# First loads in chains of three, slabs of 8, 8 and 6 hidden blocks, the last one run group by group, and one pool of nine buffers

## The chip, the cores and the metric

The kernel runs on all 8 cores of one Trainium2 chip, one launch, each core with one of the eight sequences of the batch. The cores share nothing. The metric is the device time in microseconds of the slowest core, the median over runs. TensorE is the matrix engine, VectorE, ScalarE and GpSimd are the three other engines (DVE, ACT and POOL in the rows), SyncE (SP) only issues transfers. There are two queues of transfers here: that of GpSimd (q0), which converts float32 to bfloat16 on the way and carries all large weights, and that of SyncE (q1).

## The reference

Four layers, for x of 2048 positions by 1024 channels per core:

```python
for l in range(4):
    proj = x @ w_in[l]                          # 1024 -> 2176 columns
    ya = gb * causal_conv3(gc * xa)             # 384 columns, depthwise
    yb = (trailing_mean(p, 2/4/8/16) - p) @ w_pool * pool_scale   # 256 columns
    yc = u * (w_spatial @ norm(gelu(v)) + b)    # 384 columns, chunks of 128 positions
    h = layer_norm(ALPHA * x + concat(ya, yb, yc) @ w_o[l])
    x = layer_norm(ALPHA * h + (silu(h @ Wg) * (h @ Wu)) @ Wd)    # hidden width 2816
```

Here u and v have gone through gelu. The hidden width is 22 blocks of 128.

## The kernel before

**Data.** X holds the residual stream in float32, 16 tiles (i) of 128 positions. XT holds it transposed in bfloat16. BIG has 8 blocks of 128 channels by 2048 positions in bfloat16: it holds the mixers' outputs (blocks 0 to 2 the convolution, 3 and 4 the pooling, 5 to 7 the spatial gate), and later the hidden blocks of a slab. Positions are worked in four groups (n) of 512, which are four tiles each. W is a pool of eight buffers of 128x2048 bfloat16 for every large weight.

**Stages of a layer.** `mixers` runs twice, over groups 0 and 1 and over groups 2 and 3, and loads its weights both times: two loads of w_v (v0, v1), seven of w_chunks (c0 to c6, two chunks of 128 columns each). `sgu_v` (L509) multiplies one tile by w_v and normalises it; `chunk_mm` (L494) is eight matmuls that make one chunk for one group. `pooled` takes three buffers of the pool T, `conv` two, `sgu_u` one of the pool E. `sgu_out` (L550, L556, L559) mixes over positions and multiplies by u. `project` (L651) multiplies by w_o and adds to X; `layer_norm` and `cast_transpose` then make XT anew. `ffn` goes over three slabs of hidden blocks, 6, 8 and 8. For a slab it first makes all hidden blocks (`gate_up`, L665, sixteen matmuls for one block and group), then multiplies by w_down for all 16 tiles (L700, two halves of 512 columns for each tile) and adds to X (`residual`, L476). In the last slab each tile's residual is followed by its layer norm (L461 to L470), and in the last layer by the store. After `project` the layer norms of tiles 8 to 15 are put off and run one at a time between the first blocks of slab 0 (`catch_up`).

**Start.** SyncE loads x, four tiles at once, then each further tile once the XT of four tiles before is made; the tile is cast on VectorE (L441), transposed on TensorE (L451) and copied by ScalarE (L455). GpSimd's queue takes v0, v1, c0 to c5 at once, until W is full. The small parameters of a layer (mask, w_spatial, BT, GSG, WC, PSC, four blocks of w_pool) come as loads of their own, and some of layer 1's have nothing that holds them back.

**Order.** Each operation is written down with its reads and writes. `Sched.order` then makes each engine's list: it plays the program with estimated durations and gives every engine, as it comes free, the operation that can start first, and of those the one with the lowest prio, mostly the order in the program. Pools give buffers in that play (with limits per class, such as at most two of E for U); on the chip a later user waits for the earlier one's last reader. GpSimd's computing and its weight loads stand in one list, in order: a load that waits for its buffer holds up what stands behind it. TensorE's eight accumulator banks P are a pool too, at most four for class F (`project`, `gate_up`, down).

## Time and profile before

| | |
|---|---|
| median of 3 runs | 2636.99 us (2636.37 to 2637.74) |
| the profiled execution | 2636.52 us |
| its span, slowest core (core 4) | 2634.7 us |
| spans of the eight cores | 2627.0 to 2634.7 us |
| mean granted TensorE clock of the cores | 0.993 to 0.995 |
| TensorE busy | 2565.3 us, 97% of the span |
| VectorE, ScalarE, GpSimd busy | 1314.1, 747.6, 406.8 us |

The span is the time from the first to the last instruction of one core. The execution's time is 1.8 us longer than that span. What TensorE did not use is 69.4 us of idle time; time at a lower clock counts as busy.

### The profile page before, as it was taken

To read this page: it belongs to the slowest core of one execution; us is meant where nothing else is said; L and a number is where in the kernel's file an instruction comes from. 1 tells how busy PE (TensorE), PEld (TensorE's weight loads), DVE (VectorE), ACT (ScalarE), POOL (GpSimd) and SP (SyncE) were. 2 spreads that over 40 slices of the span, in tenths; PEclk is the share of its full clock that TensorE was granted. 3 is DMA by queue.
4 is the path that set the end of the run, shared out by engine and by line. 5 is a ranking of instruction groups with operands and counts; after the bars stand their busy time and mean duration, and the time that the engine had idled before them with its cause. 6 is when DMAs were issued, how large, how long until landed. Compare 5 with 4: busy or idle time off the path is not lost.

```text
span 2634.7 us, 36696 instructions; the slowest of 8 cores (2627.0 to 2634.7 us)
## 1 busy us (share of the span) xinstructions
PE 2565.3 (97%) x12320; PEld 1176.5 (45%) x12320; DVE 1314.1 (50%) x2441; ACT 747.6 (28%) x1273; POOL 406.8 (15%) x673
## 2 busy tenths in 40 slices
PE   6999999999999999999999999999999999999997
PEld 3444444444444444444444444444444444444443
DVE  4767331314987632231687754222178774413229
ACT  3534101012653401101365340110146433010112
POOL 3421000000442100000144110000015411000001
PEclk9999999999999999999999999999999999999999
DMA  7644422032455523222254443322226534321303
GB/s 169 130 71 73 80 47 41 13 60 40 80 90 96 92 49 56 40 41 34 44 94 88 83 81 53 59 33 48 37 45 105 102 67 78 59 33 24 56 9 128
DMA packets 162933, 173.00 MB, mean 66 GB/s; under 512 B 126272, under 2 KB 128448, under 8 KB 162752
## 3 DMA queue, kind: packets, MB, share of 16 engines
q0 software_dynamic: 32960, 113.39, 25.7%
q1 hardware_dynamic: 129792, 57.28, 10.2%
q8 instruction: 103, 1.69, 0.3%
q14 instruction: 78, 0.64, 0.1%
HBM read 246.27 MB, written 8.39 MB: 97 GB/s over the span
## 4 chain that ended last, share of the span: by engine, by line
PE 92%; DVE 2%; issue 2%; POOL 2%; ACT 1%; DMA 1%; DVEq 0%; POOLq 0%; ACTq 0%; SPq 0%
PE P L665 46%; PE P L700 23%; PE P L494 13%; PE P L651 8%; PE P L509 2%; POOL SM L524 1%; DMA W<-w_v 1%; DVE X L465 0%; POOL T L604 0%; DVE T L591 0%; DMA X<-x 0%; POOL SM L523 0%; PE P L550 0%; ACT VN L537 0%; PE P L620 0%
## 5 line engine op out<-in xcount | busy, mean ns | idle before, releaser
L665 PE MATMUL P<-XT,W 128*128 128x512 bf16 x5632 | 1217.5, 379 | 0.0
L665 PEld LDWEIGHTS P<-XT,W 128*128 128x128 bf16 x5632 | 551.0, 98 | 664.5
L670 DVE TENSOR_TENSOR BIG<-P,E 128x512 bf16<-128x512 f32 x352 | 243.4, 691 | 870.7 <-PE P L665 852.8
L700 PE MATMUL P<-W,BIG 128*128 128x512 bf16 x2816 | 609.7, 379 | 0.0
L669 ACT ACTIVATE E<-P 128x512 f32<-128x512 f32 x352 | 209.9, 596 | 1287.4 <-PE P L665 1287.4
L476 DVE SCALAR_TENSOR_TENSOR X<-X,P 128x512 f32<-128x512 f32 x512 | 346.8, 686 | 277.8 <-PE P L700 234.5
L494 PE MATMUL P<-XT,W 128*128 128x512 bf16 x1792 | 413.7, 387 | 25.9 <-DVE T L618 5.6
L700 PEld LDWEIGHTS P<-W,BIG 128*128 128x128 bf16 x2816 | 275.5, 98 | 332.3
L494 PEld LDWEIGHTS P<-XT,W 128*128 128x128 bf16 x1792 | 175.3, 99 | 239.9 <-issue 45.0
L651 PE MATMUL P<-W,BIG 128*128 128x512 bf16 x1024 | 222.3, 379 | 0.0
L463 ACT ACTIVATE JUNK<-X,MVB 128x1024 bf16<-128x1024 f32 x128 | 146.4, 1144 | 114.3 <-DVE MVB L461 111.8
L470 DVE SCALAR_TENSOR_TENSOR X<-X,MVB,BBUF 128x1024 f32<-128x1024 f32 x128 | 164.0, 1281 | 18.4 <-POOL MVB L469 18.2
L469 POOL TENSOR_TENSOR MVB<-MVB,CNH 128x1 f32<-128x1 f32 x128 | 95.3, 747 | 483.3 <-DVE MVB L467 385.4
L465 DVE SCALAR_TENSOR_TENSOR X<-X,MVB,GBUF 128x1024 f32<-128x1024 f32 x128 | 164.1, 1285 | 10.6 <-ACT JUNK L463 10.1
L439 ACT ACTIVATE XB<-X 128x1024 bf16<-128x1024 f32 x112 | 118.1, 1054 | 164.9 <-DVE X L470 62.7
L396 POOL DMA_DIRECT2D W<-w_gu_t x88 | 47.0, 538 | 762.0 <-PE P L700 382.9
L651 PEld LDWEIGHTS P<-W,BIG 128*128 128x128 bf16 x1024 | 99.9, 98 | 120.4
L396 POOL DMA_DIRECT2D W<-w_dn_t x44 | 23.5, 538 | 529.3 <-PE P L665 486.8
L509 PE MATMUL P<-W,XT 128*128 128x384 bf16 x512 | 93.2, 335 | 11.1 <-DMA W<-w_v 6.7
L524 POOL TENSOR_TENSOR SM<-SM,CNH 128x6 f32<-128x6 f32 x64 | 93.7, 1465 | 6.0 <-POOL SM L523 0.4
L509 PEld LDWEIGHTS P<-W,XT 128*128 128x128 bf16 x512 | 50.5, 100 | 49.3 <-issue 15.0
L537 ACT ACTIVATE VN<-S,SM 128x64 bf16<-128x64 f32 x192 | 66.8, 427 | 5.1 <-DVE SM L532 5.0
(62 smaller groups left out, 964.5 us busy)
## 6 DMA issues: line engine op xcount, KB each, us to landing
W<-w_gu_t POOLq DMA_DIRECT2D x88, 512.0 KB, 6.7
W<-w_chunks POOLq DMA_DIRECT2D x56, 512.0 KB, 7.1
W<-w_dn_t POOLq DMA_DIRECT2D x44, 512.0 KB, 5.2
X<-x SPq DMA_DIRECT2D x16, 512.0 KB, 10.5
W<-w_o_t POOLq DMA_DIRECT2D x16, 512.0 KB, 7.5
out<-X SPq DMA_DIRECT2D x16, 512.0 KB, 2.6
W<-w_v POOLq DMA_DIRECT2D x16, 384.0 KB, 5.7
GBUF<-ln_g SPq DMA_DIRECT2D x8, 512.0 KB, 3.8
```

The lines of the kernel that those rows point to most:

```text
L463: S.add("act", lambda e: e.activation(out=xb.handle[:], in_=X[:, i, :], func=AF.Square, bias=s(2), scale=1.0, accum_out=s(3)), reads=[(mv, ...
L465: S.add("dve", lambda e: e.scalar_tensor_tensor(out=X[:, i, :], in0=X[:, i, :], scalar=s(2), in1=GBUF[:], op0=ALU.add, op1=ALU.mult), read ...
L470: S.add("dve", lambda e: e.scalar_tensor_tensor(out=X[:, i, :], in0=X[:, i, :], scalar=s(5), in1=BBUF[:], op0=ALU.mult, op1=ALU.add), read ...
L476: S.add("dve", lambda e: e.scalar_tensor_tensor(out=xs, in0=xs, scalar=ALPHA if alpha else 1.0, in1=pv.handle[:], op0=ALU.mult, op1=ALU.ad ...
L494: r = e.matmul(o.handle[:], lhsT=w[:, half, k, :], rhs=XT[:, k, n * 512:(n + 1) * 512], start=(k == 0), stop=(k == 7))
L509: r = e.matmul(pv.handle[:, 0:SW], lhsT=XT[:, k, i * 128:(i + 1) * 128], rhs=w[:, k % 4, :], start=(k == 0), stop=(k == 7))
L524: S.add("pool", lambda e: e.tensor_tensor(out=r(6), in0=r(5), in1=CNH[:, 0:6], op=ALU.pow), reads=[(sm, 5), sm, "CNH"], writes=[(sm, 6)], ...
L651: r = e.matmul(pv.handle[:], lhsT=BIG[:, k, i * 128:(i + 1) * 128], rhs=w[:, k % 2, nh * 512:(nh + 1) * 512], start=(k == 0), stop=(k == 7))
L665: r = e.matmul(o.handle[:], lhsT=wv[:, h, k, :], rhs=XT[:, k, n * 512:(n + 1) * 512], start=(k == 0), stop=(k == 7))
L669: S.add("act", lambda e: e.activation(out=t.handle[:], in_=pg.handle[:], func=AF.Silu), reads=[pg], writes=[t], dur=0.6, table="silu")
L670: S.add("dve", lambda e: e.tensor_tensor(out=BIG[:, ml, n * 512:(n + 1) * 512], in0=pu.handle[:], in1=t.handle[:], op=ALU.mult), reads=[pu ...
L700: r = e.matmul(pv.handle[:], lhsT=BIG[:, kk, i * 128:(i + 1) * 128], rhs=w[:, kk % 2, nh * 512:(nh + 1) * 512], start=(kk == 0), stop=(kk ...
```

## The change

The diff has five parts. (1) The first loads of layer 0, x tiles and weights of both queues together, get one written order; load k may be issued when load k-3 has landed. (2) GSG, WC and PSC become one load of 14 columns; the small loads of the next layer all wait for a cell of the slab stage, and the first gain and bias (GBUF, BBUF) for the XT of tile 12. (3) Every weight load must follow the one before it in the program's order (`heir`, `follow`). (4) The slabs are 8, 8 and 6 blocks; slab 0 has all eight gate weights resident and lets `catch_up` run after every second block; the last slab is worked group by group, with the down products of group n-1 after the blocks of group n, and two of its three down weights loaded into blocks 6 and 7 of BIG, which a slab of 6 leaves free. (5) The pools T (six of 528 columns) and E (three of 512) become one pool T of nine, with at most one for U and three for F.

```diff
-SLABS = ((0, 6), (6, 8), (14, 8))
+SLABS = ((0, 8), (8, 8), (16, 6))
@@ order
+            if op.heir is not None:
+                op.heir.npred -= 1
+                op.heir.ready = max(op.heir.ready, start + dur)
+                if op.heir.npred == 0:
+                    ready[op.heir.eng].append(op.heir)
@@ pools
+        for k in (6, 7):
+            S.pool(f"W{k}", [BIG[:, k, :]])
-        S.pool("T", [sb(f"T{p}", [128, 528]) for p in range(6)])
-        S.pool("E", [sb(f"E{p}", [128, 512]) for p in range(3)], {"U": 2, "F": 2})
+        S.pool("T", [sb(f"T{p}", [128, 528]) for p in range(9)], {"U": 1, "F": 3})
@@ load_small
-            sp_load(lambda: BT[:], b_sp_d[l], [("BT", j, h) for j in range(3) for h in range(2)], 196608)
-            sp_load(lambda: GSG[p][:], sgu_gT_d[l], [("GSG", p)])
-            sp_load(lambda: WC[p][:], w_convT_d[l], [("WC", p)])
-            sp_load(lambda: PSC[p][:], pscale_d[l], [("PSC", p)])
+            sp_load(lambda: BT[:], b_sp_d[l], [("BT", j, h) for j in range(3) for h in range(2)], 196608, reads=after)
+            sp_load(lambda: SMP[p][:], smallp_d[l], [("GSG", p), ("WC", p), ("PSC", p)], 7168, reads=after)
@@ ffn
+                if last:
+                    wd = [wload(w_dn_d[l, (m0 + kk) // 2], spare=(6, 7, None)[kk // 2]) for kk in range(0, nm, 2)]
+                if si != 1:
+                    for n in range(NG):
+                        for ml in range(nm):
+                            gate_up(ws[ml], ml, n)
+                            if si == 0 and n < 2 and ml % 2:
+                                catch_up([("BIG", ml - 1, 4 * n)])
+                        if last and n > 0:
+                            for t in range(4):
+                                down(wd, nm, 4 * n - 4 + t, si, after)
+                if not last:
+                    wd = [wload(w_dn_d[l, (m0 + kk) // 2]) for kk in range(0, nm, 2)]
+                for i in range(12 if last else 0, NT):
+                    down(wd, nm, i, si, after)
@@ first loads
+        order = "x0 v0 v1 x1 x2 x3 c0 c1 x4 x5 c2 x6 c3 x7 c4 c5 x8 c6 x9 x10 x11 x12 x13 x14 x15".split()
+        for k, what in enumerate(order):
+            kind, i = what[0], int(what[1:])
+            after, mark = [("LD", k - 3)] if k > 2 else [], [("LD", k)]
+            if kind == "x":
+                sp_load(lambda i=i: X[:, i, :], x_d[i * 128:(i + 1) * 128, :], [("X", i), ("X", i, 0), ("X", i, 1)] + mark, 786432, reads=after)
+                cast_transpose(i, "dve")
...
-            load_gb(l, 1)
+            load_gb(l, 1, [("XT", 12)] if li == 0 else ())
```

`down` is the old inner part of the tile loop, with the same matmuls, as a function.

## Rows read from the trace of the kernel before

**Rows 1.** Page, parts 1 and 5: busy time and costliest groups.

```profile
...
PE 2565.3 (97%) x12320; PEld 1176.5 (45%) x12320; DVE 1314.1 (50%) x2441; ACT 747.6 (28%) x1273; POOL 406.8 (15%) x673
...
L669 ACT ACTIVATE E<-P 128x512 f32<-128x512 f32 x352 | 209.9, 596 | 1287.4 <-PE P L665 1287.4
...
```

**Rows 2.** Windows of core 4, the columns in the first line.

```profile
...
core 4: us, PE busy (x) PEld busy (x) DVE busy (x) ACT busy (x) POOL busy (x), PEclk, DMA share, GB/s
0.00:231.80 231.80, 198.51 (x1064) 95.84 (x1065) 150.84 (x309) 96.97 (x174) 70.87 (x130) 0.96 0.57 112
...
687.70:821.60 133.90, 127.61 (x689) 60.44 (x688) 110.45 (x221) 71.50 (x144) 64.11 (x105) 0.99 0.63 103
...
2617.40:2634.70 17.30, 0.04 (x1) 0.00 (x0) 12.73 (x22) 3.73 (x6) 2.19 (x4) 0.65 0.37 152
...
```

**Rows 3.** TensorE timeline, first 50 us: start, us, instructions, idle before.

```profile
...
8.18 1.01 PE L451 MATMUL P<-ident_b,XB 128*128 128x128 bf16 x8 [8.18 <-DVE XB L441]
15.86 2.72 PE L509 MATMUL P<-W,XT 128*128 128x384 bf16 x8 [6.67 <-DMA W<-w_v]
...
41.22 3.57 PE L494 MATMUL P<-XT,W 128*128 128x512 bf16 x8 [5.56 <-DVE T L618]
...
48.99 8.80 PE L494 MATMUL P<-XT,W 128*128 128x512 bf16 x40
...
```

**Rows 4.** TensorE timeline later: 57 us, 231 us, 779 us.

```profile
...
57.63 0.61 PE L451 MATMUL P<-ident_b,XB 128*128 128x128 bf16 x8
58.07 1.89 PE L494 MATMUL P<-XT,W 128*128 128x512 bf16 x8
...
231.84 83.04 PE L665 MATMUL P<-XT,W 128*128 128x512 bf16 x384
...
779.06 3.17 PE L494 MATMUL P<-XT,W 128*128 128x512 bf16 x8 [2.47 <-POOL HALO L576]
...
```

**Rows 5.** TensorE's waits of the whole run: releaser, us, times, longest.

```profile
...
PE P L494 <- DVE T L618: 5.6, 1, 5.6
PE P L494 <- DVE MVB L467: 5.3, 3, 2.2
PE P L494 <- POOL HALO L576: 4.9, 2, 2.5
PE P L494 <- DVE T L591: 4.6, 4, 2.5
...
PE P L494 <- DVE T L614: 2.4, 1, 2.4
...
```

**Rows 6.** DMA queues, 0 to 60 us: packets, MB, share of 16 engines.

```profile
...
q0 software_dynamic: 1792, 4.00, 41.1%
q1 hardware_dynamic: 3456, 6.00, 38.6%
...
```

**Rows 7.** Page, part 6: DMA issues, KB each, us to landing.

```profile
...
W<-w_dn_t POOLq DMA_DIRECT2D x44, 512.0 KB, 5.2
...
out<-X SPq DMA_DIRECT2D x16, 512.0 KB, 2.6
...
```

**Rows 8.** SyncE timeline: DMA issues, start and us.

```profile
...
19.26 3.02 SPq L401 DMA_DIRECT2D GBUF<-ln_g  x1
...
31.38 6.46 SPq L401 DMA_DIRECT2D X<-x  x4
...
```

**Rows 9.** Groups of VectorE by line: busy us, mean ns.

```profile
...
L556 DVE SCALAR_TENSOR_TENSOR P<-P,GSG,BT 128x512 f32<-128x512 f32 x48 | 35.3, 752 | 4.5 <-PE P L550 4.4
...
L559 DVE TENSOR_TENSOR BIG<-P,E 128x512 bf16<-128x512 f32 x48 | 32.6, 686 | 8.4 <-ACT E L565 7.8
...
```

**Rows 10.** VectorE timeline of the last tiles.

```profile
...
2611.40 0.14 DVE L467 TENSOR_SCALAR MVB<-MVB 128x1 f32<-128x1 f32 x1
...
2615.19 0.15 DVE L467 TENSOR_SCALAR MVB<-MVB 128x1 f32<-128x1 f32 x1
...
2623.55 0.08 DVE L476 DVE_READ_ACCUMULATOR X<-X,P 128x1 f32 x1
...
```

More of the change, by code:

```diff
@@ L36 @@
     __slots__ = ("eng", "fn", "dma", "deps", "raw", "milestone", "count", "sem", "idx", "name", "dur", "prio",
-                 "allocs", "vts", "succ", "npred", "ready", "end", "issue", "table", "nbytes")
+                 "allocs", "vts", "succ", "heir", "follow", "npred", "ready", "end", "issue", "table", "nbytes")
     def __init__(self, eng, fn, dma, name):
@@ L52, in __init__ @@
         self.succ = []
+        self.heir = None
+        self.follow = False
         self.npred = 0
@@ L395, in wload @@
             wloads.append(nat)
-            S.add("pool", lambda e: e.dma_start(out=v.handle[:, 0:n], in_=src), writes=[v] + v.cells, dma=True,
+            o = S.add("pool", lambda e: e.dma_start(out=v.handle[:, 0:n], in_=src), reads=after, writes=[v] + v.cells + list(mark), dma=True,
                   dur=0.8, nbytes=128 * n * 4, prio=min(nat, ahead))
+            if wlast:
+                wlast[-1].heir = o
+                o.follow = True
+            wlast.append(o)
             return v
@@ L479, in build_program, with mixers @@
         v3 = lambda h: h[:].rearrange("p (h d) -> p h d", d=64)
[L481 removed]
+        def mixers(l, hf, pre=None):
             lp = l % 2
[L483 to L484 removed]
+            wv, wc = pre or ([wload(w_v_d[l, h], 1536) for h in range(2)], [wload(w_c_d[l, q]) for q in range(7)])
             where = {c: (wc[q // 2], q % 2) for q, c in enumerate(CHUNKS)}
@@ L668, in gate_up, with down, mm @@
                 S.add("pe", mm, reads=[w] + [("XT", 4 * n + t) for t in range(4)], writes=[o], dur=8 * mm_us(512), hold=[t] if h == 0 else ())
-            S.add("act", lambda e: e.activation(out=t.handle[:], in_=pg.handle[:], func=AF.Silu), reads=[pg], writes=[t], dur=0.6, table="silu")
-            S.add("dve", lambda e: e.tensor_tensor(out=BIG[:, ml, n * 512:(n + 1) * 512], in0=pu.handle[:], in1=t.handle[:], op=ALU.mult),
+            S.add("act", lambda e: e.activation(out=t.handle[:, 0:512], in_=pg.handle[:], func=AF.Silu), reads=[pg], writes=[t], dur=0.6, table="silu")
+            S.add("dve", lambda e: e.tensor_tensor(out=BIG[:, ml, n * 512:(n + 1) * 512], in0=pu.handle[:], in1=t.handle[:, 0:512], op=ALU.mult),
                   reads=[pu, t], writes=[("BIG", ml, 4 * n + q) for q in range(4)], dur=0.69)
+        def down(wd, nm, i, si, after):
+            mv = S.vt("MV") if si == len(SLABS) - 1 else None
+            for nh in range(2):
+                pv = S.vt("PS", "F")
+                def mm(e, nh=nh, pv=pv):
+                    for kk in range(nm):
+                        w = wd[kk // 2].handle[:, :].rearrange("p (kc n) -> p kc n", n=D)
+                        r = e.matmul(pv.handle[:], lhsT=BIG[:, kk, i * 128:(i + 1) * 128], rhs=w[:, kk % 2, nh * 512:(nh + 1) * 512],
+                                     start=(kk == 0), stop=(kk == nm - 1))
+                    return r
+                S.add("pe", mm, reads=wd + [c for w in wd for c in w.cells] + [("BIG", kk, i) for kk in range(nm)], writes=[pv], dur=nm * mm_us(512))
+                residual(i, nh, pv, si == 0, mv)
+            if mv is not None:
+                after(i, mv)
         def ffn(l, after, catch_up, nxt):
             for si, (m0, nm) in enumerate(SLABS):
-                if si == 0:
-                    ws = [wload(w_gu_d[l, m0 + ml]) for ml in range(nm)]
-                    for n in range(NG):
-                        for ml in range(nm):
-                            gate_up(ws[ml], ml, n)
-                            if n < 2 and n + ml > 0:
-                                catch_up([("BIG", ml - 1, 4 * n)] if ml else [("BIG", nm - 1, 0)])
-                else:
+                last = si == len(SLABS) - 1
+                if si == 1:
                     for ml in range(nm):
@@ new lines, in ffn @@
+                            if nxt is not None:
+                                load_small(nxt, [("BIG", 0, 0)])
+                else:
+                    ws = [wload(w_gu_d[l, m0 + ml]) for ml in range(nm)]
+                if last:
[9 more added lines that the diff above has]
+                                down(wd, nm, 4 * n - 4 + t, si, after)
```

80 lines of the change are left out of this document (30 added, 50 removed).

## The prediction

> **What bounds the kernel now.** I read the page's busy times first: TensorE is busy for 2565.3 of 2634.7 us, the next engine for half of that [rows 1]. So only TensorE's idle and slow time can be won, unless matmuls go away, and none do: the diff moves hidden blocks between slabs and leaves 22 blocks, 16 tiles and every product in place.
>
> Next come the windows, cut where the stages change: they say where TensorE loses. A warm layer's mixers last 133.9 us with 127.6 us busy [rows 2]. Eight matmuls in it are `project`'s and one group of eight ran slow (3.17 us where the same form takes 1.89 [rows 4]), so the mixers' own work is 127.6 - 1.7 - 1.3 = 124.6 us, and a warm layer loses about 7.6 us there. One matmul of 512 columns costs 83.04/384 = 0.216 us [rows 4]. Layer 0 up to its slab stage is then 124.6 us, plus 16 transposed tiles of 0.44 us each (start to start in [rows 4]), plus 256 matmuls of `project`, 55.3 us: 186.9 us, in a window of 231.8 us. Layer 0's start loses 44.9 us. At the end TensorE is through at 2617.4 and the span lasts 17.3 us more [rows 2]. So some 45 us lie in the start, 3 x 7.6 = 23 us in the mixers of layers 1 to 3, and 17 us in the tail. The list of TensorE's waits shows none in the slab stages. Its largest items that name a T buffer's readers (L618, HALO L576, L591, L614) sum to 17.5 us; the 5.3 us on L467 fall while VectorE does put-off layer norms [rows 5].
>
> The timeline shows how the start loses. The first matmul waits 8.18 us for x, the first `sgu_v` until 15.86 for w_v, and it then runs at the clock's lower level, 1.2 GHz (2.72 us for eight) [rows 3]. By 49.0 us TensorE has done four `sgu_v` (eight matmuls each at about 1.34 us), four transposes of tiles, five chunks of eight matmuls and two small ones: 5.4 + 1.8 + 8.6 + 0.4 = 16.2 us. 32.8 us of the 44.9 are lost by then, 5.56 of them on T buffers at 41 us. The reason is in the queues: over the first 60 us q0 took 41.1% and q1 38.6% of the 16 DMA engines [rows 6], which is 24.7 + 23.2 = 48 us of all of them, so nearly the whole time to about 51 us. x4 to x7 are issued only at 31.4 us, behind GBUF and others (19.3 us) on SyncE, into a full queue [rows 8].
>
> **The first loads.** Price of a load, from [rows 6]: q1 moves 6.00 MB (x0 to x7, GBUF, BBUF, about 0.7 MB of small ones) in 23.2 us, 3.86 us a MB, hence 2.0 us for a tile of x. q0 moves 4.00 MB (v0, v1, c0 to c5) in 24.7 us, 6.2 us a MB, hence 3.2 us for a chunk load and 2.4 us for half of w_v. In the new order the engines reach v1 at 1.5 + 2.0 + 4.9 + 2.8 (small loads, which nothing holds back) = 11 us, against the 15.86 of before, and x7 at 1.5 + 8 x 2.0 + 2 x 2.4 + 4 x 3.2 + 2.8 = 38 us, 40 with landing. GBUF, BBUF (4 us) and layer 1's small loads leave this stretch. By 40 us TensorE can have done seven tiles of transposes and `sgu_v`, 7 x 1.78 = 12.5 us, the eight chunks of c0 to c3 for group 0, 8 x 1.73 = 13.8 us, and 0.4: 26.7 us of work, 13.3 us lost. From then on group 1's half of those chunks is there and data are no longer the limit; c4, c5 follow every 3.2 us with four products, 6.9 us of work, each. That is 32.8 - 13.3 = 19.5 us better.
>
> Against it stands the chain. A load alone takes 5.2 us to landing (w_dn) for 3.2 us of transfer, a store 2.6 for 2.0 [rows 7]. So a hand-over can cost up to 1.9 us of a lane's time. With three lanes the other two fill it: three loads in flight hold 6 to 9.6 us of work for the engines, against those 5.2 us. Bounds for c5, sixteenth in the list, five hand-overs deep: 0, and 5 x 1.9 = 9.5 us. I take 3, nearer to hidden, since work in flight exceeds the landing time.
>
> The Trainium skill (DMA: Bandwidth & Descriptors, section Anatomy of one DMA — SWDGE (gpsimd) path) gives a GpSimd transfer a constant part of about 2.0 us, mostly completion, and so speaks against chains. By it, an estimate, the upper bound would be 10 us where the row's 1.9 gives 9.5; the trace of before has no chain that shows whether three lanes hide it.
>
> Of the remaining 44.9 - 32.8 = 12.1 us lost after 49 us, nine T buffers should save about 3.5 (L591's longest are here). But the same VectorE work, 150.8 us of the 231.8, is squeezed into less, on top of casts and copies that warm layers do not have; I give 4 back: 12.6. The start becomes 13.3 + 3 + 12.6 = 28.9 us lost: **-16 us**, bounds -25 and -8.
>
> **Pool of nine.** In the warm mixers, one wait for a T buffer with its slow matmuls (2.47 + 1.3 us [rows 4, 5]) shows the size: up to 5 us in each of three layers, some of it due to VectorE itself. Against it, `sgu_u` now has one buffer where it had two, so the next u product must wait for gelu (0.60 us [rows 1]), L556 (0.75) and L559 (0.69 [rows 9]). TensorE has other products for that time: the second half's `pooled` and `conv` behind the first half's u, and `project` for tiles 0 to 7 (27.6 us) behind the second's. I take -2.5 for T and +1 for U per layer: **-4.5 us**, bounds -15 and +3 short of the rival below.
>
> **Last slab by groups.** Between layers it is nearly neutral: the normalising of tiles 0 to 7 moves beside `gate_up`, where VectorE idles, but put-off tiles 8 to 15 stay where they were. In the last layer VectorE ends the run. Its pace there is 2615.19 - 2611.40 = 3.79 us a tile [rows 10]. Before, a tile's down product took 16 x 0.216 = 3.46 us, nearly as much. Now it takes 12 x 0.216 = 2.6. TensorE's end stays, so the last eight tiles start at 2617.4 - 96 x 0.216 = 2596.7. VectorE begins 1.3 us later and needs up to 8 x 3.79 = 30.3 us: the last residual ends between 2625.9 (without the last tile's own norm, 2.4 us) and 2628.3, against 2623.6 now [rows 10]. The norm and store behind it, 11.1 us to 2634.7, stay. So **+3.5 us**, bounds +2.3 and +4.7.
>
> **At nothing.** Gate weights: eight of W are now needed in slab 0 while `project` holds four. The last four are issued at its end, when four blocks, 4 x 3.46 = 13.8 us, are ahead; a landing takes 5.2 us and 3.2 per further load. If that cover were gone, each layer would pay 5.2 us. Down weights of the last slab have all of two groups. Forced order (`heir`): the list's order in the trace is already that of the program. Packed parameters: SyncE's issue time is off the path once x leads.
>
> **Sum.** -16 - 4.5 + 3.5 = -17 us. Against the profiled 2636.5 (2634.7 + 1.8) this gives 2619.5; the median shown is 0.5 above it. I forecast 2619.
>
> **The rivals.**
> A. As summed, 2619; its own range 2609 to 2627. Chance 0.53.
> B. After the data are in, layer 0 loses no more than a warm layer, 13.3 + 7.6 = 21 us, so -24; T waits vanish, -15; tail +2.3. 2600. For it: nearly all late waits name T. Against: casts and copies share the stage. 0.13.
> C. Little change: what the loads win, the denser mixers of layer 0 lose again. VectorE needs 151 us up to 231.8 whatever the order; if its chains set the pace the start wins 8, T nothing, the tail loses 4.7: 2633. 0.15.
> D. Slower: the one buffer for U. Place: L494 for u, 12 in a layer, 48 in all. Gap if nothing covers: 0.60 + 0.75 + 0.69 = 2.0 us, 98 us in all. It decides from a quarter uncovered on (24 us, more than 17 + 5). At a third: +32, 2651. For it: at each half's end u products are what is left. Against: TensorE has `project` ready. 0.12.
> E. The chain starves the engines by its upper bound: 6.5 us more than taken, and it reaches x8 to x15 too: 2628. 0.07. By the page's constant, too, it would be about 2628.
>
> **Chances and range.** A measurement tells 0.2%, 5 us, from no change: the bounds are 2632 and 2642. Faster: A, B, E and a fifth of C, 0.76. Same: most of C, 0.12. Slower: D, 0.12. The range goes from B's time to C's with the terms' bounds, 2598 to 2636, which leaves D and the edges of B and C, under 2 in 10.
>
> **What would show it.** First `sgu_v` at 11 to 12 us instead of 15.9; x7 landed by about 42; first L665 near 216 instead of 231.8; DMA engines near full to 45 us (if they show gaps, E). Waits for T readers under half of 17.5 us. Waits of L494 on L559 would be D. TensorE's end to the span's end 20 to 22 us instead of 17.3. I would be wrong if TensorE's idle time after 60 us grew, or if weights came late in slab 0.

## The result and the profile after

The changed kernel takes 2631.07 us (median), the kernel before 2636.37 on the same chips: ratio 0.9973, 95% interval 0.996 to 0.9986. In some executions, three of the changed kernel's seven among them, the cores of one die or both show a lower granted clock and the time is longer; all ratios and stages here leave such cores and executions out, so that three kernels (e9, e21, e22) have no ratio and of e21 only cores 4 to 7 are read. The ratio is the fair measure: 0.27% faster, 7.1 us of the 17 forecast. The medians differ by 5.3 us only, because 2631.07 is an outlier: the next execution below it took 2627.34.

The profiled execution is that of 2631.07 us, with a span of 2629.5 us (core 4 again). I cut every trace at two points: the start of the first gate product of layer 0 (L673 after, L665 before) and the start of TensorE's last matmul, the end of its down products. The columns are means over the eight cores, us; the stretch is from the first to the second point, the tail from there to the span's end.

| kernel | first gate product | stretch | tail | span | ratio to before |
|---|---|---|---|---|---|
| before | 229.0 | 2383.3 | 17.7 | 2630.0 | 1 |
| changed | 217.4 | 2384.5 | 20.9 | 2622.8 | 0.9973 |
| forecast for the change | -16 | -4.5 | +3.5 | -17 | |
| measured | -11.6 | +1.2 | +3.2 | -7.2 | |

The mean span of the kernel before varies by 3.6 us between its executions (2627.6 to 2631.2 us), so the +1.2 of the stretch cannot be told from no change. What moves the stretch lies in the mixers alone: the slab stage of each layer, from its first gate product to the next layer's first `sgu_v`, lasts 455.8 us before and after (mean of the cores, layers 0 to 2), and just as long in every other kernel of the next two sections that I cut so (e1, e2, e3, e9).

Core 4 alone, on which the time hangs, has -12.4, +3.9 and +3.3: -5.2. Its +3.9 goes with one late transfer (below); the other seven cores have spans of 2619.5 to 2623.8 us. These are the changed kernel's page, part 1, and its windows of core 4: the stage up to the first gate product, layer 1's mixers up to the first product of `project`, and the tail; they answer to [rows 1, 2]. The second window ends earlier in the work than the one in [rows 2], and this trace lacks 240 of the 12320 matmuls, so TensorE's busy times are not to be set against those of before.

```profile
PE 2547.4 (97%) x12080; PEld 1175.1 (45%) x12320; DVE 1328.5 (51%) x2441; ACT 745.0 (28%) x1273; POOL 400.4 (15%) x673
```

```profile
core 4: us, PE busy (x) PEld busy (x) DVE busy (x) ACT busy (x) POOL busy (x), PEclk, DMA share, GB/s
0.00:219.40 219.40, 191.61 (x1047) 94.08 (x1066) 150.16 (x309) 96.35 (x174) 70.42 (x122) 0.99 0.58 117
675.20:800.70 125.50, 118.87 (x638) 56.84 (x649) 105.96 (x210) 71.79 (x145) 58.72 (x98) 0.97 0.55 91
2608.90:2629.50 20.60, 0.11 (x1) 0.00 (x0) 14.55 (x26) 4.15 (x8) 3.18 (x4) 0.60 0.37 149
```

VectorE's 150 us of the first stage are the same and fit into 12 us less. The granted clock of that stage rose from 0.96 to 0.99. The start on TensorE, against [rows 3]:

```profile
7.92 1.01 PE L460 MATMUL P<-ident_b,XB 128*128 128x128 bf16 x8 [7.92 <-DVE XB L450]
13.32 2.72 PE L517 MATMUL P<-W,XT 128*128 128x384 bf16 x8 [4.39 <-DMA W<-w_v]
...
21.99 2.76 PE L517 MATMUL P<-W,XT 128*128 128x384 bf16 x8
...
30.00 5.13 PE L502 MATMUL P<-XT,W 128*128 128x512 bf16 x23
...
44.17 1.67 PE L502 MATMUL P<-XT,W 128*128 128x512 bf16 x7 [0.71 <-DVE T L625]
...
50.04 0.61 PE L460 MATMUL P<-ident_b,XB 128*128 128x128 bf16 x8
```

Of the 5.56 us wait for a T buffer at 41 us 0.71 are left. But the second `sgu_v` starts 9 us after the first, and the eighth tile is transposed at 50. SyncE's and GpSimd's timelines show why:

```profile
10.15 3.32 SPq L412 DMA_DIRECT2D X<-x  x3
...
20.72 48.51 SPq L412 DMA_DIRECT2D X<-x  x11
```

```profile
19.94 1.22 POOL L403 DMA_DIRECT2D W<-w_chunks  x2 [14.03 <-DMA X<-x]
...
32.69 0.61 POOL L403 DMA_DIRECT2D W<-w_chunks  x1 [9.35 <-DMA W<-w_chunks]
...
38.68 0.61 POOL L403 DMA_DIRECT2D W<-w_chunks  x1
```

The three loads of the first row are x2 (issued at 10.15), x1 (10.58) and x3 (13.15); c0 and c1 go at 19.9, c2 at 32.7. x1 had to wait for x0 alone, which landed at 6.99. But in the list that the planner writes for SyncE x2 stands ahead of x1, and x2 waits for v0, landed at 10.08: the planner's own estimate has v0 landing before x0 (5.4 against 8.3 us). TensorE's waits over the whole run, against [rows 5]:

```profile
PE P L502 <- DVE T L625: 14.6, 4, 4.7
PE P L460 <- DVE XB L450: 12.1, 3, 7.9
PE P L502 <- DVE VN L537: 4.5, 1, 4.5
PE P L517 <- DMA W<-w_v: 4.4, 1, 4.4
PE P L517 <- DMA XT<-XB: 3.9, 1, 3.9
PE P L502 <- DVE BIG L602: 3.4, 6, 0.7
```

Every wait that the forecast counted on in layers 1 to 3 has left the list, and one new one of 4.6 us in each of these layers, for the T buffers of `pooled` (L625 is its last use of one by VectorE for group 0), has come in. The wait for XT<-XB is the 3.9 us of core 4 in layer 2: the transposing transfer before it took 13.8 us to land where the median is 3.1. The tail on VectorE, against [rows 10]: last residual and last norm, in the changed kernel and then the last norm before.

```profile
2615.58 0.08 DVE L485 DVE_READ_ACCUMULATOR X<-X,P 128x1 f32 x1
...
2624.26 1.28 DVE L479 SCALAR_TENSOR_TENSOR X<-X,MVB,BBUF 128x1024 f32<-128x1024 f32 x1 [0.80 <-POOL MVB L478]
```

```profile
2630.39 1.28 DVE L470 SCALAR_TENSOR_TENSOR X<-X,MVB,BBUF 128x1024 f32<-128x1024 f32 x1 [0.80 <-POOL MVB L469]
```

Counted from TensorE's last matmul (2617.06 us before, 2608.63 after) the last residual ends its sum after 6.5 us before and 6.95 us now; from there to the last norm's L470 or L479 it is 6.84 and 8.68 us, and from that to the span's end 4.3 and 5.3.

### The profile page after: what moved, and what is told of

Same layout as the page of the kernel before. It is cut to its first block, busy times and chain, and to the rows that moved or that the text cites. A ratio compares the mean times of both kernels' runs of the same rounds, so it can differ in the third digit from the quotient of the medians.

```text
span 2629.5 us, 36557 instructions; the slowest of 8 cores (2619.5 to 2629.5 us)
## 1 busy us (share of the span) xinstructions
PE 2547.4 (97%) x12080; PEld 1175.1 (45%) x12320; DVE 1328.5 (51%) x2441; ACT 745.0 (28%) x1273; POOL 400.4 (15%) x673
## 4 chain that ended last, share of the span: by engine, by line
PE 90%; issue 3%; DVE 2%; DMA 2%; POOL 2%; ACT 1%; DVEq 0%; POOLq 0%; ACTq 0%; SPq 0%
PE P L673 45%; PE P L689 23%; PE P L502 11%; PE P L659 8%; PE P L517 2%; DMA XT<-XB 1%; POOL SM L532 1%; DMA W<-w_chunks 0%; ACT VN L545 0%; PE P L558 0%; POOL T L612 0%; DMA X<-x 0%; DMA W<-w_v 0%; POOL SM L531 0%; DVE X L474 0%
## 5 line engine op out<-in xcount | busy, mean ns | idle before, releaser
L673 PE MATMUL P<-XT,W 128*128 128x512 bf16 x5517 | 1212.8, 379 | 6.1
L673 PEld LDWEIGHTS P<-XT,W 128*128 128x128 bf16 x5632 | 551.0, 98 | 664.6
L678 DVE TENSOR_TENSOR BIG<-P,T 128x512 bf16<-128x512 f32 x352 | 242.8, 690 | 766.9 <-PE P L673 708.3
L677 ACT ACTIVATE T<-P 128x512 f32<-128x512 f32 x352 | 209.5, 595 | 1247.7 <-PE P L673 1247.6
L689 PE MATMUL P<-W,BIG 128*128 128x512 bf16 x2257 | 515.9, 379 | 2.5
L502 PE MATMUL P<-XT,W 128*128 128x512 bf16 x1745 | 406.8, 385 | 26.9 <-DVE T L625 14.6
L689 PEld LDWEIGHTS P<-W,BIG 128*128 128x128 bf16 x2304 | 225.4, 98 | 271.9
L659 PE MATMUL P<-W,BIG 128*128 128x512 bf16 x1003 | 222.4, 379 | 1.2 <-ACT T L573 0.2
L478 POOL TENSOR_TENSOR MVB<-MVB,CNH 128x1 f32<-128x1 f32 x128 | 85.9, 671 | 761.8 <-DVE MVB L476 460.4
L479 DVE SCALAR_TENSOR_TENSOR X<-X,MVB,BBUF 128x1024 f32<-128x1024 f32 x128 | 164.1, 1282 | 43.3 <-POOL MVB L478 42.6
L659 PEld LDWEIGHTS P<-W,BIG 128*128 128x128 bf16 x1024 | 100.1, 98 | 120.7
L689 PE MATMUL P<-BIG 128*128 128x512 bf16 x503 | 130.9, 379 | 0.5
L532 POOL TENSOR_TENSOR SM<-SM,CNH 128x6 f32<-128x6 f32 x64 | 91.6, 1433 | 2.8 <-POOL HALO L584 0.3
L689 PEld LDWEIGHTS P<-BIG 128*128 128x128 bf16 x512 | 50.1, 98 | 60.4
L403 POOL DMA_DIRECT2D W<-w_dn_t x36 | 19.5, 542 | 343.3 <-PE P L673 343.3
```

What stands on the lines that cost most here:

```text
L479: S.add("dve", lambda e: e.scalar_tensor_tensor(out=X[:, i, :], in0=X[:, i, :], scalar=s(5), in1=BBUF[:], op0=ALU.mult, op1=ALU.add), read ...
L502: r = e.matmul(o.handle[:], lhsT=w[:, half, k, :], rhs=XT[:, k, n * 512:(n + 1) * 512], start=(k == 0), stop=(k == 7))
L659: r = e.matmul(pv.handle[:], lhsT=BIG[:, k, i * 128:(i + 1) * 128], rhs=w[:, k % 2, nh * 512:(nh + 1) * 512], start=(k == 0), stop=(k == 7))
L673: r = e.matmul(o.handle[:], lhsT=wv[:, h, k, :], rhs=XT[:, k, n * 512:(n + 1) * 512], start=(k == 0), stop=(k == 7))
L677: S.add("act", lambda e: e.activation(out=t.handle[:, 0:512], in_=pg.handle[:], func=AF.Silu), reads=[pg], writes=[t], dur=0.6, table="silu")
L678: S.add("dve", lambda e: e.tensor_tensor(out=BIG[:, ml, n * 512:(n + 1) * 512], in0=pu.handle[:], in1=t.handle[:, 0:512], op=ALU.mult), re ...
```

## Experiments: the parts one by one

**The loads alone (e1).** Parts 1 to 3 stay; slabs, with the whole of `ffn`, and pools are as before. Against the changed kernel, in short:

```diff
-SLABS = ((0, 8), (8, 8), (16, 6))
+SLABS = ((0, 6), (6, 8), (14, 8))
-        S.pool("T", [sb(f"T{p}", [128, 528]) for p in range(9)], {"U": 1, "F": 3})
+        S.pool("T", [sb(f"T{p}", [128, 528]) for p in range(6)])
+        S.pool("E", [sb(f"E{p}", [128, 512]) for p in range(3)], {"U": 2, "F": 2})
```

> The kernel before with the ordered and chained first loads, the packed and held-back parameters and the forced order of weight loads; slabs and pools as before. Theory: the gain is all in the start and the other parts take from it. Then the slab stage starts about 12 us earlier than before (near 217 to 220 us), the tail stays at 17 us, and the time is 10 to 13 us under before (2624 to 2626). Rival 1: the pool of nine is needed for the start's gain; then this gives 5 us or less. Rival 2: the loads gain the full 16 to 19 us that was forecast and the pool loses some of it; then the slab stage starts by 215 us.

**The slabs alone (e2)** and **the pool alone (e3)**, each on the kernel before and shown in short (e2 has the slab loop of the change too):

```diff
-SLABS = ((0, 6), (6, 8), (14, 8))
+SLABS = ((0, 8), (8, 8), (16, 6))
+        for k in (6, 7):
+            S.pool(f"W{k}", [BIG[:, k, :]])
```

> The kernel before with slabs of 8, 8, 6, the last one group by group, its down weights in blocks 6 and 7. Theory: TensorE does the same work and ends as before, VectorE ends later: time from TensorE's end to the span's end 20 to 21 us instead of 17.3, the whole 3 to 4 us over before. Rival: the layer norms that move beside gate_up free VectorE in the mixers of layers 1 to 3, which win 1 to 3 us each, and the whole is faster than before by 2 to 5 us.

```diff
-        S.pool("T", [sb(f"T{p}", [128, 528]) for p in range(6)])
-        S.pool("E", [sb(f"E{p}", [128, 512]) for p in range(3)], {"U": 2, "F": 2})
+        S.pool("T", [sb(f"T{p}", [128, 528]) for p in range(9)], {"U": 1, "F": 3})
```

> The kernel before with one pool of nine buffers. Theory: in the warm mixers VectorE sets the pace where T buffers are waited for, so nine in one pool win nothing: 187 us from a layer's first product of the mixers to its first gate product as before, time within 2 us of before. Rival 1, as forecast: 1.5 us a layer and some of the start, 6 to 9 us faster. Rival 2: the single buffer for u costs, 3 us or more slower.

**Two parts together.** e9 has the diffs of e2 and e3 together, on the kernel before:

> The kernel before with both the slabs by groups and the pool of nine, first loads as before. Alone, the slabs lost 13 us between the first gate product and the last down product, the pool 19 us, mean over the cores. Theory: the two losses cancel each other whatever the loads are: that stretch lasts 2384 to 2386 us, the slab stage starts near 222 us as with the pool alone, the tail is 20 to 21 us, the whole 2 to 5 us over or at the time before. Rival: the loss is cancelled by the loads' part (the forced order of weight loads); then the stretch lasts 2400 us or more and the whole is 10 us slower than before.

e10 is the changed kernel with the old pools:

```diff
-        S.pool("T", [sb(f"T{p}", [128, 528]) for p in range(9)], {"U": 1, "F": 3})
+        S.pool("T", [sb(f"T{p}", [128, 528]) for p in range(6)])
+        S.pool("E", [sb(f"E{p}", [128, 512]) for p in range(3)], {"U": 2, "F": 2})
```

> The changed kernel with the two pools of before (six T, three E). Theory: without the pool of nine the slabs lose their 13 us whatever the loads are: the slab stage starts at 223 to 225 us, the stretch lasts 2394 to 2398 us, the whole is 9 to 14 us slower than before. Rival: with the forced order of weight loads the slabs lose nothing: the stretch is at 2385 us, the whole within 3 us of before.

| parts | first gate product | stretch | tail | ratio, 95% |
|---|---|---|---|---|
| loads (e1) | 224.2 | 2384.0 | 17.7 | 0.9987 (0.9977 to 0.9997) |
| slabs (e2) | 227.8 | 2396.3 | 20.0 | 1.009 (1.0057 to 1.0123) |
| pool (e3) | 222.2 | 2402.3 | 17.7 | 1.005 (1.0036 to 1.0064) |
| slabs, pool (e9) | 223.1 | 2383.3 | 20.0 | none |
| loads, slabs (e10) | 223.7 | 2397.7 | 20.0 | 1.0074 (1.0046 to 1.0102) |

Three things follow. The start adds up: loads -4.8, pool -6.8, together -11.6. The tail is the slabs' alone. The stretch does not add up at all: slabs +13.0, pool +19.0, both 0.0. e1 came out as its rival 1 expected (5 us or less). The theory of e2 had the tail right and the stretch wrong; that of e3 was wrong, and its rival 2, slower for want of u buffers, fits in the sign alone, since no long wait names them. The theories of e9 and e10 held, but e10 is 19 us slower than before by the ratio, not 9 to 14. TensorE's waits from 600 to 2200 us, for e2 and then e3, show that each alone lands on other and longer waits:

```profile
PE P L496 <- DVE T L593: 11.7, 4, 4.2
PE P L552 <- DVE VN L531: 10.2, 3, 3.4
PE P L496 <- DVE T L616: 5.2, 6, 1.3
```

```profile
PE P L493 <- DVE T L590: 11.5, 6, 2.9
PE P L493 <- DMA XT<-XB: 10.6, 3, 3.7
PE P L493 <- DVE T L616: 7.6, 3, 2.7
```

So a pool with more buffers to give can lengthen TensorE's waits for buffers of that very pool: 21.1 us here in layers 1 to 3, where the kernel before has 8.7 (HALO L576, L614 and L591). No price by the piece describes that.

## Experiments: the chain, the u buffer, the tail

**Five loads in flight (e5)**, against the changed kernel:

```diff
-            after, mark = [("LD", k - 3)] if k > 2 else [], [("LD", k)]
+            after, mark = [("LD", k - 5)] if k > 4 else [], [("LD", k)]
```

> The changed kernel with five loads in flight in place of three (a load waits for the one five before it). Theory: three lanes leave the DMA engines idle at hand-overs (their share was 0.68 to 0.87 in the stretches of 10 us from 11 to 60 us, with a hole at 20 to 22 us), and a weight load that waits holds up GpSimd's list. With five the share is over 0.9 to 45 us, x7 and c3 land 3 to 6 us earlier, and the slab stage starts 3 to 5 us earlier than with three; 3 to 5 us faster than the changed kernel. Rival: transfers are not the limit after 40 us, VectorE is; then nothing after 60 us moves and the time is that of the changed kernel within 2 us.

Windows of 10 us of core 4 of the changed kernel, from 10 to 60 us, and then of core 5 of e5, from 10 to 50 us:

```profile
10.00:20.00 10.00, 3.62 (x16) 1.79 (x16) 2.20 (x5) 1.04 (x3) 0.06 (x1) 1.00 0.90 242
20.00:30.00 10.00, 7.40 (x42) 4.51 (x43) 4.12 (x12) 6.59 (x13) 3.18 (x4) 1.00 0.79 134
30.00:40.00 10.00, 8.12 (x55) 4.09 (x56) 5.61 (x17) 4.03 (x10) 7.22 (x12) 1.00 0.68 186
40.00:50.00 10.00, 8.93 (x72) 4.77 (x67) 9.17 (x22) 6.87 (x12) 5.79 (x12) 1.00 0.81 163
50.00:60.00 10.00, 9.21 (x53) 4.72 (x55) 9.21 (x20) 7.03 (x16) 5.00 (x10) 1.00 0.72 207
```

```profile
10.00:20.00 10.00, 3.27 (x16) 1.75 (x16) 1.85 (x4) 1.83 (x3) 1.10 (x2) 1.00 1.05 224
20.00:30.00 10.00, 4.61 (x35) 2.74 (x36) 5.68 (x17) 5.92 (x13) 4.08 (x7) 0.92 0.97 258
30.00:40.00 10.00, 10.00 (x49) 4.68 (x48) 5.45 (x12) 5.13 (x12) 4.82 (x10) 0.74 1.02 249
40.00:50.00 10.00, 10.00 (x73) 5.44 (x72) 8.56 (x21) 6.96 (x14) 6.27 (x9) 1.00 0.96 182
```

The DMA share is the number before the last: 0.68 to 0.90 with three in flight, 0.96 to 1.05 with five. Yet e5 gains nothing, as its rival expected: first gate product 219.6 against 217.4, ratio 0.9972 (0.996 to 0.9985). TensorE's timeline in e5, and VectorE's cast of x3, show what the fuller engines cost:

```profile
15.26 2.72 PE L517 MATMUL P<-W,XT 128*128 128x384 bf16 x8 [7.04 <-DMA W<-w_v]
...
31.88 5.23 PE L502 MATMUL P<-XT,W 128*128 128x512 bf16 x16
```

```profile
26.55 0.69 DVE L450 CAST XB<-X 128x1024 bf16<-128x1024 f32 x1 [1.70 <-DMA X<-x]
```

With x1, x2 and c0 beside it, w_v lands 1.9 us later than in the changed kernel. c0 is issued 9 us earlier and lands 6 us earlier (20.7 against 26.7), and yet the first chunk starts at 31.9 us instead of 30.0: it needs x0 to x3, and x3 lands at 26.45 us where it landed at 20.66. With more in flight a load takes longer from issue to landing, the most needed ones too. TensorE is emptier from 20 to 30 us (4.61 against 7.40 us busy), and behind that the granted clock falls to 0.74 of full between 30 and 40 us (1.00 in the changed kernel).

To see when the start loses I count, in each trace, the matmuls done by a time at their full-rate price (0.216 us with 512 columns, 0.1675 with 384, 0.055 in a transpose) and take that from the time. TensorE's lost time so far, mean of eight cores:

```
by            20 us   30     40     50     60     gate (less 186.9)
before        17.7   23.3   29.3   31.4   31.3    42.1
loads         17.8   21.9   26.4   29.0   31.4    37.3
pool          17.7   23.1   25.5   26.5   27.3    35.3
changed       17.7   21.8   22.9   24.4   25.2    30.5
chain of five 17.7   23.6   24.5   25.5   26.7    32.7
```

All lose 17.7 us by 20 us: the earlier first `sgu_v` is paid back by the late second one. The pool by itself has won 4.9 us at 50. The loads by themselves have won 2.4 us at 50 and nothing at 60; with the pool of nine they keep 2.1 us at 60 (27.3 to 25.2). TensorE in e1 (core 3) shows a wait in between, for a T buffer of `pooled`:

```profile
53.19 3.14 PE L503 MATMUL P<-XT,W 128*128 128x512 bf16 x8 [1.84 <-DVE T L626]
```

**Two buffers for u (e7).**

```diff
-        S.pool("T", [sb(f"T{p}", [128, 528]) for p in range(9)], {"U": 1, "F": 3})
+        S.pool("T", [sb(f"T{p}", [128, 528]) for p in range(9)], {"U": 2, "F": 3})
```

> The changed kernel with at most two of the nine buffers for u, where it has one. Theory: the one buffer for u holds TensorE's list back from taking u products early and so leaves T buffers for the convolution; with two, the waits for T in the warm mixers grow from 4.6 us a layer to 6 us or more: 3 to 15 us slower than the changed kernel. Rival, from the forecast: one buffer for u costs about 1 us a layer; with two the kernel is 3 us faster.

First gate product 214.3, stretch 2403.0 (+18.5), ratio 1.0043 (1.0028 to 1.0058). In the changed kernel no wait of TensorE names the product that frees the u buffer (L567), so one starves nothing. Allowing a second makes the stretch longer, as the theory had it, though by more than its 15 us: the waits for L625 grow to 5.5 us a layer, and two for XT (9.8 us together) come in.

**The last layer's down products spread (e6).** Group 2's four tiles come one each after blocks 2 to 5 of group 3 instead of all after it:

```diff
                         for ml in range(nm):
                             gate_up(ws[ml], ml, n)
+                            if last and n > 0 and nxt is None and ml >= 2 and n == 3:
+                                down(wd, nm, 4 * n - 4 + ml - 2, si, after)
-                        if last and n > 0:
+                        if last and n > 0 and not (nxt is None and n == 3):
                             for t in range(4):
```

> The changed kernel, where in the last layer the four tiles of group 2 are worked between the last four hidden blocks of group 3 and no longer behind them. Theory: VectorE then starts the last four tiles without a backlog, and the time from TensorE's end to the span's end falls from 20.9 to about 15 us; the whole 5 to 6 us faster than the changed kernel. Rival: the tail is set by the last tile's own chain of norm and store (11 us) plus VectorE's pace over the last tiles however they come; then it stays over 19 us.

The tail fell from 20.9 to 15.4 us, start and stretch stayed (218.1, 2383.6), as its theory had it. Its last window and last norm:

```profile
2603.40:2618.80 15.40, 0.43 (x2) 0.00 (x0) 10.81 (x18) 3.72 (x6) 2.14 (x4) 0.64 0.39 157
```

```profile
2614.47 1.28 DVE L479 SCALAR_TENSOR_TENSOR X<-X,MVB,BBUF 128x1024 f32<-128x1024 f32 x1 [0.80 <-POOL MVB L478]
```

VectorE has 10.8 us of work left when TensorE is through, where the changed kernel leaves 14.6. e6 takes 2622.49 us, ratio 0.9954 (0.9937 to 0.9971): the fastest version, ahead of both kernels.

## Experiments: why the mixers won nothing

The new wait, in layer 1 of the changed kernel: TensorE, then VectorE, then GpSimd.

```profile
701.18 0.41 PE L558 MATMUL P<-WMT,VN 128*64 128x128 bf16 x8
706.16 6.37 PE L502 MATMUL P<-XT,W 128*128 128x512 bf16 x16 [4.57 <-DVE T L625]
```

```profile
692.96 1.01 DVE L529 SCALAR_TENSOR_TENSOR SM<-SM 128x6 f32<-128x6 f32 x1
...
698.58 1.49 DVE L537 TENSOR_TENSOR VN<-S,SM 128x384 bf16<-128x384 f32 x1
...
701.37 0.70 DVE L616 TENSOR_TENSOR T<-T 128x525 f32<-128x525 f32 x1
...
705.84 0.17 DVE L625 TENSOR_TENSOR T<-T,PINV 128x16 f32<-128x16 f32 x1
```

```profile
692.86 1.08 POOL L612 TENSOR_TENSOR T<-T 128x527 f32<-128x527 f32 x1
...
698.60 1.05 POOL L612 TENSOR_TENSOR T<-T 128x527 f32<-128x527 f32 x1
```

GpSimd's first sum of `pooled` (L612) is ready at 699.65; VectorE takes it up at 701.37, behind the statistics and norms of `sgu_v` that stand before it in its list, and reaches L625 only at 705.84. The wait costs more than its 4.57 us: behind it the granted clock is 0.56 (706.2 to 712.5 us), and sixteen products take 6.37 us where they take 3.62 at the higher level. On core 4 the three waits of layers 1 to 3 are 13.9 us and the slow products behind them 7.2. Before, all waits of these layers were 18.8 us; now they are 22.3, 3.9 of it the late transfer. The sum has hardly changed, its place has. Theory V: VectorE's load at that place sets the wait. Rival O: the order in which the planner wrote the lists does.

The next nine kernels are of a second form, in which TensorE makes XT in every layer (its way of layer 0) where the kernels compared so far use SyncE's transposing transfer. None of the edits below was run in the first form. e14 is the changed kernel in the second, e16 the kernel before.

```diff
-            if eng == "act":
-                S.add("sp", lambda e: e.dma_start_transpose(out=XT[:, :, i * 128:(i + 1) * 128], in_=xb.handle[:]), reads=[xb], writes=[("XT", i)], dma=True,
-                      dur=1.3, nbytes=600000)
-                return
```

> The changed kernel with the 112 DMA transposes of XT made on TensorE and copied by ScalarE, as layer 0 does it. It is the control for the next two. TensorE has 112 x 0.44 = 49 us more to do and ScalarE 114 us: 2670 to 2690 us. The mixers of layers 1 to 3 should still show TensorE waiting 4 to 10 us a layer with VectorE over 9 tenths busy. Rival: ScalarE's copies become what is waited for there.

> The kernel before with its DMA transposes made on TensorE in the same way. Theory: what slabs and pool do in the warm mixers depends on the order that the planner happens on; with the transposes' work changed the two kernels no longer differ by the 7 us of before, but by some other amount in that stretch (over 5 us off, either way), while the start still differs by about 12 us. Rival: the change has a worth of its own in the mixers, near zero; then the stretch from first gate to last down product differs by under 3 us between this and the control.

The stretch of e14 is 9.1 us longer than that of e16 (table below), where the first form had +1.2, and the starts differ by 11.0: the theory of e16 held. Changing how XT is made, in both kernels alike, moved the worth of the change by 8 us.

**Less VectorE work, same lists.** e15 shortens two taps of the convolution, e18 the centring of the layer norms, e21 the two sums of `sgu_v`'s statistics (e22 the same on e16). The columns beyond the ones taken are left out, so these kernels compute something else:

```diff
-in0=z.handle[:, 15:527], scalar=WC[lp][:, j, 1:2]
+in0=z.handle[:, 15:79], scalar=WC[lp][:, j, 1:2]
```

> The control with the same lists, where the convolution's two VectorE taps work on 64 of 512 columns; the rest of these sums is left out. VectorE loses about 13 us in each layer's mixers. Theory: VectorE's load there makes TensorE wait, whichever buffer a wait names; TensorE's waits between 600 and 2200 us fall by half or more against the control and the whole is 8 us or more shorter. Rival: buffers and order set the pace; the waits fall by less than a quarter and the whole by under 3 us.

```diff
-scalar_tensor_tensor(out=X[:, i, :], in0=X[:, i, :], scalar=s(2), in1=GBUF[:], ...
+scalar_tensor_tensor(out=X[:, i, 0:64], in0=X[:, i, 0:64], scalar=s(2), in1=GBUF[:, 0:64], ...
```

> Control: e14 (the changed kernel with its transposes of x made on TensorE), 2681.1 us mean span over the cores, mixers from the first gate product to the last down product 2438.9 us; TensorE waits 7.0 us early in the mixers of the first layer for the T buffer that the pooled sums hold. The centring operation of the layer norms, (x + s)*g on VectorE, is done here on 64 of its 1024 columns, which leaves the rest of the activations uncentred; the instruction lists are the same. Theory N: the layer norms put off into the mixers hold VectorE, and with it the T buffers, up. Then the wait of 7.0 us falls under 3 and the stretch is at least 3 us shorter (2436 or less). Rival O: the order in which each engine's list gives the work decides, not how long VectorE's pieces take: the wait stays at 6 to 7 us and the stretch within 1 us of 2438.9.

```diff
-tensor_reduce(out=r(0), in_=v3(V.handle), axis=AX, op=ALU.add)
+tensor_reduce(out=r(0), in_=v3(V.handle)[:, :, 0:8], axis=AX, op=ALU.add)
```

> Control: e14 (mixers and slabs, from the first gate product to the last down product, 2438.9 us). In the window of 697 to 727 us VectorE is 0.96 busy, without a gap from 694 to 720 us where TensorE then waits 2.3 us for a T buffer; the short taps (e15) and the short centring (e18) both shorten work that lies outside those 26 us. This run takes the two sums of sgu_v's statistics, which lie inside, over 8 of each 64 columns instead of all, about 0.4 us less for each of some 16 sums there (and 128 a layer in all); mean and variance come from those 8 columns, so the norm of v is only approximate. Lists and order are the same. Theory V (VectorE's queue at that place sets the wait): the three waits for that T buffer, 7.0 us in layers 1 to 3, fall under 2 and those for the statistics (4.5 us) under 2, the stretch to 2431 or less. Rival O (only the order of the lists): waits over 5 us, stretch within 2 us of 2438.9.

> Control: e16 (the kernel before with transposes made on TensorE; stretch 2429.8 us, waits for VectorE's results in layers 1 to 3 together 8.3 us). The same short statistics as in e21. Theory V: those waits shrink here too, so that the stretch falls to 2426 or less and the difference between the changed kernel and the one before in this form, +9.1 us, falls under 4: both are held by the same engine at the same place, and the change only meets it worse. Rival O: the difference stays at 7 us or more.

**Another order, same work.** SAFE is the slack in us that the planner adds to a result of another engine before a TensorE product may take it: 2.0 in e17 (changed) and e20 (before), 1.3 in e19 (changed).

```diff
-SAFE = 1.0
+SAFE = 2.0
```

> The control, same buffers, transfers and work; only the slack that the planner adds before a TensorE operation that reads another engine's result goes from 1.0 to 2.0 us, which reorders the lists. Theory: the order alone is worth microseconds in the mixers; the stretch from first gate to last down product moves by 3 us or more, either way. Rival: the resources set it; the stretch stays within 1.5 us of the control's.

> Control: e14 again (stretch 2438.9 us). Only the planner's slack is changed, from 1.0 to 1.3 us: the same instructions, buffers and loads, in another order where the planner's choice turns on it. Theory O (order decides): the stretch moves by more than 3 us in either sense, as it did with a slack of 2.0 (by -7.2, in e17). Rival R (the buffers and sizes decide, the slack of 2.0 was worth what it was for its waits): it moves by less than 3 us, and downwards.

> Control: e16 (the kernel before, with its transposes made on TensorE; stretch 2429.8 us against 2438.9 of the changed kernel in the same form and 2431.8 of that with a slack of 2.0). Only the planner's slack goes from 1.0 to 2.0. Theory O (order decides): the stretch moves by 3 us or more in either sense, with no edit of the change in it. Rival R (a slack of 2.0 is simply better by 7 us): it falls by 5 to 9 us, to about 2423, and the change would still cost 9 us in the mixers at equal slack.

| second form | first gate product | stretch | T wait, layers 1 to 3 |
|---|---|---|---|
| changed (e14) | 221.8 | 2438.9 | 7.0 |
| short taps (e15) | 221.8 | 2438.2 | 7.0 |
| short centring (e18) | 222.0 | 2438.8 | 7.0 |
| short statistics (e21) | 221.6 | 2436.6 | 6.8 |
| slack 1.3 (e19) | 221.8 | 2439.5 | 7.6 |
| slack 2.0 (e17) | 224.1 | 2431.8 | 6.2 |
| before (e16) | 232.8 | 2429.8 | |
| before, short statistics (e22) | 230.2 | 2425.1 | |
| before, slack 2.0 (e20) | 231.8 | 2431.7 | |

The waits of e14 and of e21 (core 5), 600 to 2200 us:

```profile
PE P L498 <- DVE T L621: 7.0, 3, 2.5
PE P L498 <- DVE SM L530: 4.5, 3, 1.5
```

```profile
PE P L498 <- DVE T L621: 6.8, 3, 2.6
...
PE P L498 <- DVE SM L530: 0.5, 1, 0.5
```

e15 and e18 shortened work outside the 26 us ahead of the wait and moved nothing in the stretch, so they did not try V there; e21 did. (e18's tail fell from 20.4 to 13.9 us: at the kernel's end VectorE's work does set the time.) The wait for the statistics (SM) went, as V expected; the wait for the T buffer did not, and the stretch fell by 2.3 us only. VectorE's timeline in e21, core 5, shows what it then waits for:

```profile
708.94 0.17 DVE L536 SCALAR_TENSOR_TENSOR SM<-SM 128x6 f32<-128x6 f32 x1 [0.85 <-POOL SM L528]
...
710.59 1.48 DVE L533 TENSOR_TENSOR VN<-S,SM 128x384 bf16<-128x384 f32 x1 [0.56 <-POOL SM L528]
```

What VectorE saved it lost again on GpSimd's results for the norms (L528 and the lines before it), in the order of its list, and L533 took 1.48 us beside a sum of 527 columns on GpSimd. Whether GpSimd's chain sets the wait was not tried. V, VectorE's load alone, falls as the cause of the change's cost in this form: with short statistics before (2425.1) and changed (2436.6) lie 11.5 us apart, against 9.1 without, where V expected under 4.

For O: at a slack of 1.0 the change costs 9.1 us in the stretch, at 2.0 it costs 0.1, and a kernel and its copy at 2.0 differ in nothing but the order of the lists and the buffers given with it. But the rule that O expected, 3 us or more for any new order, failed twice (e19 +0.6; e20 +1.9, which is no more than two executions of e16 lie apart), and so did the rival that a slack of 2.0 is simply better (e20 did not fall). Nor is the T wait the cost: at 2.0 the stretch fell by 7.2 us and that wait only from 7.0 to 6.2, and e16, the faster one, waits 8.5 us for T buffers in these layers. What holds is narrower: orders differ by up to 7 us at equal work in one kernel. Which choice of the planner makes the difference stays open, and so does the cause of the wait in the first form.

The start in this form moved by -11.0 us (232.8 to 221.8), as in the first form.

## Why the prediction was wrong

The sign, the range and the tail's number held; the size did not: -17 forecast, -7.1 measured by the ratio and -5.3 in the medians. Two steps failed, the first loads and the pool in the warm mixers. By its own steps:

- **The first loads, -16.5 by 50 us (19.5 less 3 for the chain): the largest miss.** Lost time by then fell by 7.0, from 31.4 to 24.4; the loads by themselves account for 2.4 and the pool by itself for 4.9, since 5.56 of the 32.8 us counted here were a wait for T. The working laid the transfers end to end at full engines: w_v there at 11 us, x7 landed at 40, c4 and c5 behind it every 3.2 us, so c5 landed at about 46. Measured on core 4: 13.1, 45.1 and 54.7 us, with a DMA share of 0.68 to 0.90, c2 issued at 32.7 us and the eighth tile's transpose at 50. I had taken the number in flight for the condition; what decided was who waits in which list. x1 was issued only at 10.6 us, behind x2, although its own condition, x0, was met at 7.0; c0 waits for x1 in turn, to 19.9; c2 is held to 32.7, and the next norms' `pow` (L532) stands behind it in GpSimd's list. For c5 the chain cost some 8 us rather than the 3 taken, near its bound of 9.5: rival E's mechanism. But e5 shows that shorter chains do not give it back: with the engines full, w_v and x3 land later. The working's mistake was to want both, full engines and each load landing as if it had them to itself. Whether an order and depth exist that win the 16.5 was not tried.
- The Trainium skill (DMA: Bandwidth & Descriptors, section Anatomy of one DMA — SWDGE (gpsimd) path) puts a constant part of about 2 us on each GpSimd transfer and so spoke against a chain. The idle shares under three in flight agree in direction; no run separated the constant.
- **Layer 0's remaining mixers, +0.5 forecast for the time after 50 us: -4.6 measured** (10.7 to 6.1 lost). I charged 4 us for denser VectorE work that did not come. Of the 4.6 the pool by itself gives 1.9 and the loads by themselves 2.4 (e3, e1), so the 3.5 taken for nine buffers were too much; the 6.1 us left fit rival B, which gave this stage a warm layer's 7.6. Over the whole start the pool is worth 6.8 us, more than the loads. So the start's -11.6 comes out of two wrong terms that partly cancel.
- **The pool in the warm mixers, -4.5: +1.2 measured** in the stretch, which is no gain; this step failed too. The waits named went away; one of 4.6 us a layer, with about 2.4 us of slow products behind it, took their place. The sign of wrongness that asked for T waits under half of 17.5 us came: L625 alone has 14.6. The bound was right (-15 to +3), the value was not: I priced a wait as if its removal left the rest of the schedule as it was. e3, +19 for the same edit without the slabs, lies outside even that bound.
- **The tail, +3.5: +3.2.** The number is right and so is the engine: VectorE trails further behind, and e6 takes that away by spreading the tiles. The place is wrong. The last residual was to come 2.3 to 4.7 us later and the 11.1 us behind it to stay; it comes 0.5 us later, because VectorE does residuals ahead of norms, and behind it the norms take 1.8 us more and the last store 1.0. That these sum to 3.2 is in part luck.
- **Gate weights, forced order and packed parameters at nothing** were not tried singly; but the slab stages last 455.8 us before and after, so nothing was lost there.
- **Rivals.** D (u starves): no; no wait names u, and e7 with two buffers is slower. B (2600): no, though its rest of the start came true. C (the denser mixers take it all back) named VectorE, which is indeed busy for 105.96 of the 125.5 us of layer 1's mixers, but the start did not give its gain back, and in the second form a lighter VectorE (e21) did not free TensorE there.

## What to carry to other kernels

Price a chain of loads by where each load stands in its queue's list and what stands behind it, not by bytes in flight, and read that list as the planner wrote it, not as the program states it. When a planner with buffer pools writes the order, the edits' effects do not add (+13 and +19 gave 0): build the combinations, and take 7 us of 2400 as what a new order alone has done here (e17). Work at a kernel's end can be measured by itself, and moving TensorE's last products so that the finishing engine trails by less was the surest gain here, 5.5 us.

## What the runs showed of the hardware that was not expected

- GpSimd's sum of 527 columns holds up VectorE: in the rows above, the product L537, with a median of 0.56 us, took 1.49, and L529, with a median of 0.17, took 1.01. L529 ended with GpSimd's L612 (693.97 and 693.94 us), L537 0.4 us behind it, less than its own duration. Three of the five L612 from 600 to 760 us did this, about 0.9 us each. The sum L525, which reads one input, met one of them and took its median time, 0.55 us. The Trainium skill (Advanced Engine Details and Errata, section GPSIMD Details) says that GpSimd shares a read and a write interface with VectorE and conflicts with instructions that read two inputs from SBUF; both of these do.
- Transposing transfers do not all land alike: each core has 112 with a median of 3.1 us in both kernels, but the longest of any core took 8.6 us before; after the change each core has one of 9.1 to 19.4 us. The one that TensorE was seen waiting for, 13.8 us, cost core 4 3.9 us. Why they became longer was not tried.
- DMA engines at 0.96 to 1.05 of their time instead of 0.68 to 0.90 brought nothing between 10 and 50 us: w_v and x3 landed 1.9 and 5.8 us later.
